# First weight blocks on ScalarE's DMA queue, with other buffers, copies, row loads and late states in a hybrid encoder layer

**Profiler page.** How to read it: one execution, slowest core, us unless ns; L and a number is a source line. 1 busy time by engine, 2 the same in 40 slices (tenths; PEclk the granted TensorE clock), 3 DMA queues, 4 the chain that set the end, 5 groups by cost and what they waited for, 6 DMA issues and landing times.

```text
span 833.3 us, 18489 instructions; the slowest of 8 cores (809.0 to 833.3 us)
## 1 busy us (share of the span) xinstructions
PE 702.1 (84%) x5707; PEld 400.1 (48%) x5785; DVE 503.9 (60%) x885; ACT 410.6 (49%) x838; POOL 472.8 (57%) x935
## 2 busy tenths in 40 slices
PE   1536899688988798979978997799998998998986
PEld 1524566433645565545654555556443443444432
DVE  3469879868478769956984745473743432333432
ACT  4667665556458668846783456446420120220220
POOL 0199999775999999999999999700000000000000
PEclk9998999899889999979998999999999999999998
DMA  6949358897155557447513282446502402403204
GB/s 198 221 146 189 33 68 122 149 131 115 17 87 78 115 72 106 77 92 96 86 52 117 86 186 84 139 140 215 216 1 70 133 1 78 125 0 127 76 1 151
DMA packets 108663, 87.45 MB, mean 105 GB/s; under 512 B 78336, under 2 KB 93016, under 8 KB 106712
## 3 DMA queue, kind: packets, MB, share of 16 engines
q1 hardware_dynamic: 80088, 65.27, 29.2%
q0 software_dynamic: 25504, 16.52, 16.8%
q10 hardware_dynamic: 2976, 4.49, 1.6%
HBM read 83.66 MB, written 33.54 MB: 141 GB/s over the span
## 4 chain that ended last, share of the span: by engine, by line
PE 65%; DVE 11%; ACT 7%; issue 7%; DMA 6%; SPq 2%; ACTq 0%; DVEq 0%
PE ps L312 65%; ACT PT L1239 2%; DVE SC L1306 2%; DVE xnb L1312 2%; DMA szb_d<-szb 2%; DVE ps L1306 1%; DMA wrow<-k_norm_w 1%; SPq L364 1%; DMA szr<-szb_d 1%; DMA ldt<-ssm_log_dt 1%; DVE nst L1319 1%; ACT rden L1217 1%; ACT rden L1216 1%; DVE qbf L1306 1%; DMA out<-xres 1%
## 5 line engine op out<-in xcount | busy, mean ns | idle before, releaser
L312 PE MATMUL ps<-WA,xnT 128*128 128x512 bf16 (+1 forms) x987 | 155.2, 309 | 24.5 <-DVE qbf L1306 18.1
L312 PEld LDWEIGHTS ps<-WA,xnT 128*128 128x128 bf16 x1024 | 79.2, 101 | 92.6 <-issue 46.2
L312 PE MATMUL ps<-xnT,wg 128*128 128x512 bf16 x502 | 115.0, 379 | 0.6
L1299 ACT ACTIVATE sga<-ps,bias 128x512 f32<-128x512 f32 x32 | 22.0, 688 | 139.0 <-PE ps L312 138.8
L1239 ACT ACTIVATE PT<-ps 128x1024 bf16<-128x1024 f32 (+2 forms) x64 | 61.2, 957 | 36.6 <-PE ps L312 36.6
L312 PEld LDWEIGHTS ps<-xnT,wg 128*128 128x128 bf16 x512 | 50.0, 98 | 60.7 <-issue 0.5
L1306 DVE TENSOR_TENSOR PT<-PT,s_band 128x1024 bf16<-128x1024 bf16 (+2 forms) x64 | 53.8, 840 | 37.5 <-ACT PT L1239 37.0
L312 PE MATMUL ps<-wo,mixT 128*128 128x512 bf16 x252 | 60.5, 402 | 11.0 <-DVE mixT L1306 10.8
L510 POOL TENSOR_TENSOR SX<-SUE,PRE 128x64 bf16<-128x64 f32 x127 | 68.9, 542 | 0.5 <-POOL NEWR L510 0.5
L312 PE MATMUL ps<-QKT 64*128 64x128 bf16 (+3 forms) x624 | 49.7, 286 | 21.5 <-ACT PT L1239 16.1
L510 POOL TENSOR_TENSOR PRE<-M,NEWR 128x128 f32<-128x128 f32 x127 | 63.8, 503 | 0.0
(11 more groups left out here) (191 smaller groups left out, 1485.4 us busy)
## 6 DMA issues: line engine op xcount, KB each, us to landing
xin<-x SPq DMA_DIRECT2D x16, 512.0 KB, 10.4
xres<-x SPq DMA_DIRECT2D x16, 512.0 KB, 4.1
out<-xres SPq DMA_DIRECT2D x16, 512.0 KB, 4.9
VA<-vtok SPq DMA_DIRECT2D x64, 64.0 KB, 3.2
wg_d<-w_in POOLq DMA_DIRECT2D x4, 1024.0 KB, 11.3
za_d<-zas ACTq DMA_DIRECT2D x16, 256.0 KB, 2.2
zal<-za_d SPq DMA_DIRECT2D x16, 256.0 KB, 3.3
wg<-wg_d SPq DMA_DIRECT2D x4, 1024.0 KB, 13.7
```

The lines of the kernel that those rows point to most:

```text
L312: return T.matmul(out, lhsT, rhs, start=start, stop=stop, skip_group_check=True)
L1299: A.activation(out=M.sga[n % 2][:], in_=pt[:], func=AF.Sigmoid, bias=M.bgate[:, k:k + 1]).then_inc(S(kind), 1)
```

**Old kernel.**

| what | before |
|---|---|
| median of 3 runs | 824.16 us |
| the profiled execution's own time | 834.73 us |
| its span (slowest core, core 6) | 833.3 us |
| spans of the 8 cores | 809.0 to 833.3 us |
| TensorE matmul busy | 702.1 us (84%) |
| VectorE / ScalarE / GpSimd busy | 503.9 / 410.6 / 472.8 us |
| mean granted TensorE clock, core 6 | 0.956 |

**Computes.**

```python
h = rms_norm(x, norm_w)
u_a, z_a, q, k, v, z_b, g = split(h @ w_in)        # w_in: 1024 x 6144
# attention branch: 8 slots, 3 dilated bands (window 128/512/2048, dilation 1/4/16)
q, k = rope_partial(rms_norm(q, q_norm_w)), rope_partial(rms_norm(k, k_norm_w))
attn = softmax-weighted sum over the 3 bands of dilated_band_attention(q, k, v)
y_b = (attn * silu(z_b)) @ w_proj_attn
# state-space branch: 32 groups, 64 complex states, both directions
y_s = gelu(bidir_s5(u_a, lam, log_dt, B, C, d))
val, gate = split(y_s @ w_glu + b_glu)
y_a = (val * sigmoid(gate) * silu(z_a)) @ w_proj_ssm
mix = sigmoid(g_a + b) * y_a + sigmoid(g_b + b) * y_b
out = x + mix @ w_out
```

**Modification.** The five loads of the first weight blocks go from SyncE's queue to ScalarE's, behind its parameter loads; the norm-weight rows and the rope table go out ahead of x tile 6. The z_b results have seven buffers instead of three. Of the copies of Bex, VectorE does four (9, 11, 13, 15) instead of eight, and ScalarE the rest. GpSimd issues part of its weight copies later, inside the scan, and from step 88 on computes only the odd states; VectorE writes the states of the last 40 steps in ten calls of late_states. The multiplications by szr move from the first four gelu steps of VectorE to steps 0, 9, 10 and 11, and some loads of the late part change their order.

```diff
+KD = 88
...
+BEXV = [9, 11, 13, 15]
...
-    M.NEWR = sb("NEWR", SCAN + 1536, [128, 8, 32, 2], F32)
+    M.NEWR = sb("NEWR", SCAN + 1536, [128, 16, 32, 2], F32)
+    M.EVP = sb("EVP", VA0 + 16384, [128, 4, 32, 2, 2], F32)
+    M.EVS = sb("EVS", TMP + 6656, [128, 4, 32, 2], F32)
...
-    M.szb = [sb("szb%d" % i, VA1 + 15232 + 1024 * i, [128, 512], BF16) for i in range(3)]
+    M.szb = [sb("szb%d" % i, a, [128, 512], BF16) for i, a in enumerate(
+        [VA1 + 15232 + 1024 * i for i in range(3)] + [P2_ + 4096 + 1024 * i for i in range(4)])]
...
-            load_wa0(Y, blk)
...
+            if blk == 1:
+                for k, nm in enumerate(("q_norm_w", "k_norm_w")):
+                    Y.dma_start(out=M.wqk[:, k, :], in_=dr[nm].unsqueeze(0).broadcast_to([128, 64])).then_inc(S("d_wqk"), 16)
+                for k, nm in enumerate(("q_norm_w", "k_norm_w")):
+                    for half in range(2):
+                        Y.dma_start(out=M.wrow[k:k + 1, 64 * half:64 * half + 64], in_=dr[nm].unsqueeze(0)).then_inc(S("d_wqk"), 16)
+                Y.dma_start(out=M.ropeb[:], in_=dr["c_rope"]).then_inc(S("d_wqk"), 16)
             if blk < 4:
                 load_x(5 + blk)
-        for blk, nm in enumerate(("q_norm_w", "k_norm_w")):
-            Y.dma_start(out=M.wqk[:, blk, :], in_=dr[nm].unsqueeze(0).broadcast_to([128, 64])).then_inc(S("d_wqk"), 16)
-        for blk, nm in enumerate(("q_norm_w", "k_norm_w")):
-            for half in range(2):
-                Y.dma_start(out=M.wrow[blk:blk + 1, 64 * half:64 * half + 64], in_=dr[nm].unsqueeze(0)).then_inc(S("d_wqk"), 16)
-        Y.dma_start(out=M.ropeb[:], in_=dr["c_rope"]).then_inc(S("d_rope"), 16)
...
+            if v == 0:
+                for n in range(2, 9):
+                    load_za(n)
+                Y.wait_ge(S("late_x"), 10)
+                Y.dma_start(out=M.wps[:], in_=wps_d).then_inc(S("d_wps"), 16)
+        for n in range(9, 16):
             load_za(n)
         for i in range(4):
             n = (0, 2, 1, 3)[i]
+            if i == 0:
+                Y.dma_start(out=M.wpa[:], in_=wpa_d).then_inc(S("d_wpa"), 16)
...
-                store_WA(2 + (n > 5), (n - 1) % 5) if n < 11 else w_in_cols(wza_d, 512, 512, "c_wa3")
+                if n % 2 == 1 and n < 10:
+                    store_WA(2, n // 2)
...
+            if k == 3:
+                w_in_cols(wza_d, 512, 512, "c_wa3")
+            if k in (7, 11, 15, 19, 23):
+                store_WA(3, (k - 7) // 4)
...
-            prd, tot, new = M.PRD[k % 2], M.SUM[k % 2], M.NEWR[:, i]
-            pre, toe, between = M.PRE[k % 2], M.SUE[k % 2], M.SX[:, :, :, 2 + 2 * k]
+            prd, tot, new = M.PRD[k % 2], M.SUM[k % 2], M.NEWR[:, i if k < KD else k % 16]
+            even = 0 < k <= KD
+            if even:
+                p = (k + k // KD) % 2
+                pre, toe, between = M.PRE[p], M.SUE[p], M.SX[:, :, :, 2 + 2 * k]
...
+            if k == KD + 1:
+                G.wait_ge(S("even_x"), KD)
+            elif k == KD + 8:
+                G.wait_ge(S("conv"), KD // 8)
+            elif k >= KD + 16 and k % 4 == 0:
+                G.wait_ge(S("late_x"), (k - KD - 16) // 4 + 1)
...
-                    T.wait_ge(S("conv"), 12 if blk == 0 else 16)
-                    T.wait_ge(S("even_x"), 95 if blk == 0 else 127)
+                    T.wait_ge(S("conv"), KD // 8)
+                    T.wait_ge(S("even_x"), KD)
+                    T.wait_ge(S("late_x"), 2 if blk == 0 else 10)
...
+        for blk in range(5):
+            load_wa0(A, blk)
...
-                if n >= 3:
-                    A.wait_ge(S("d_szb%d" % (n % 3)), 16 * (n // 3))
-                A.activation(out=M.szb[n % 3][:], in_=pt[:], func=AF.Silu).then_inc(S("zb"), 1)
-            elif kind == "bex" and n % 2 == 0:
+                if n >= 7:
+                    A.wait_ge(*szb_stored(n - 7))
+                A.activation(out=M.szb[n % 7][:], in_=pt[:], func=AF.Silu).then_inc(S("zb"), 1)
+            elif kind == "bex" and n not in BEXV:
...
+        for q in (10, 11, 12, 13):
+            A.wait_ge(*szb_stored(q))
...
+        def late_states(j):
+
+            k = KD + 4 * j
+            V.wait_ge(S("scan_x"), k + 4)
+            st = M.NEWR[:, k % 16:k % 16 + 4]
+            n = 4 if j < 9 else 3
+            V.tensor_copy(out=M.SX[:, :, :, 3 + 2 * k:10 + 2 * k:2], in_=st.rearrange("p s g r -> p g r s"))
+            if j:
+                V.wait_ge(S("late_x"), j)
+            else:
+                V.wait_ge(S("d_vin"), 768)
+            tt(M.EVP[:, 0:n], M.M8[:].unsqueeze(1).broadcast_to([128, n, 32, 2, 2]),
+               st[:, 0:n].unsqueeze(3).broadcast_to([128, n, 32, 2, 2]), ALU.mult).then_inc(S("late_p"), 1)
+            V.wait_ge(S("late_p"), 2 * j + 1)
+            tt(M.EVS[:, 0:n], M.EVP[:, 0:n, :, :, 0], M.EVP[:, 0:n, :, :, 1], ALU.add).then_inc(S("late_p"), 1)
+            V.wait_ge(S("late_p"), 2 * j + 2)
+            between = M.SX[:, :, :, 4 + 2 * k:4 + 2 * k + 2 * n - 1:2]
+            tt(between, between, M.EVS[:, 0:n].rearrange("p s g r -> p g r s"), ALU.add).then_inc(S("late_x"), 1)
...
+                if hp == 3 and 5 <= t < 20 and t % 2 == 1:
+                    late_states((t - 5) // 2)
...
-            elif kind == "gelu" and n < 4:
-                V.wait_ge(S("d_szr"), 16 * (n + 1))
-                tt(M.HB[n][:], M.HB[n][:], M.szr[:], ALU.mult).then_inc(S("hbz"), 1)
+            elif kind == "gelu" and n in (2, 6):
+                late_states(8 if n == 2 else 9)
+            elif kind == "gelu" and n in (0, 9, 10, 11):
+                v = n - 8 if n else 0
+                V.wait_ge(S("d_szr"), 16 * (v + 1))
+                tt(M.HB[v][:], M.HB[v][:], M.szr[:], ALU.mult).then_inc(S("hbz"), 1)
```

More of the change, by code:

```diff
@@ L278, in build @@
     M.CT = sb("CT", SCAN + 4608, [128, 2, 32, 16], F32)
-    M.BBk = sb("BBk", SCAN + 5120, [128, 2, 32, 16], BF16)
+    M.BBk = sb("BBk", SCAN + 5632, [128, 2, 32, 16], BF16)
     M.Kall = [sb("Kall%d" % i, VA0 + 1920 * i, [16, 4, 15, 16], BF16) for i in range(8)]
@@ L343, in freed, with szb_stored @@
         kind, n = ring[m]
-        if kind in ("bex", "ut"):
+        if kind == "bex":
+            return (S("bexv"), BEXV.index(n) + 1) if n in BEXV else (S("bex"), n + 1 - sum(b < n for b in BEXV))
+        if kind == "ut":
             return S(kind + "v" if n % 2 else kind), n // 2 + 1
         return S(kind), sum(key[0] == kind for key in ring[:m + 1])
+    def szb_stored(q):
+        i = q % 7
+        return S("d_szb%d" % i if i < 3 else "d_x%d" % (i - 3)), (0 if i < 3 else 64) + 16 * (q // 7 + 1)
     def proj_bank(n):
@@ L402, in v_orders @@
                 Y.wait_ge(S("ca"), NCA)
-                for i, n in enumerate((96, 80, 80)):
-                    Y.wait_ge(S("d_szb%d" % i), n)
+                for q in range(9, 16):
+                    Y.wait_ge(*szb_stored(q))
             for q in range(4):
@@ L433, in sync_program @@
             Y.wait_ge(S("zb"), q + 1)
-            Y.dma_start(out=szb_d[q % 4, :, 512 * (q // 4):512 * (q // 4) + 512], in_=M.szb[q % 3][:]).then_inc(S("d_szb%d" % (q % 3)), 16)
+            Y.dma_start(out=szb_d[q % 4, :, 512 * (q // 4):512 * (q // 4) + 512], in_=M.szb[q % 7][:]).then_inc(szb_stored(q)[0], 16)
         for hp in range(1, 4):
@@ L445, in load_za @@
             elif n == 10:
-                Y.wait_ge(S("conv"), 16)
+                Y.wait_ge(S("late_x"), 10)
             elif n == 14:
@@ L474, in sync_program @@
             Y.dma_start(out=M.szr[:], in_=szb_d[v]).then_inc(S("d_szr"), 16)
-        Y.dma_start(out=M.wps[:], in_=wps_d).then_inc(S("d_wps"), 16)
-        for n in range(2, 16):
+            if v == 0:
+                for n in range(2, 9):
+                    load_za(n)
+                Y.wait_ge(S("late_x"), 10)
+                Y.dma_start(out=M.wps[:], in_=wps_d).then_inc(S("d_wps"), 16)
+        for n in range(9, 16):
             load_za(n)
@@ L479, in sync_program @@
             n = (0, 2, 1, 3)[i]
+            if i == 0:
+                Y.dma_start(out=M.wpa[:], in_=wpa_d).then_inc(S("d_wpa"), 16)
             Y.dma_start(out=M.wg[n][:], in_=wg_d[i]).then_inc(S("d_wg%d" % n), 16)
-            if i == 1:
-                Y.dma_start(out=M.wpa[:], in_=wpa_d).then_inc(S("d_wpa"), 16)
         Y.dma_start(out=M.wo[:], in_=wo_d).then_inc(S("d_wo"), 16)
@@ L641, in odd_states @@
             G.tensor_copy(out=M.SX[:, :, :, 3 + 16 * b:18 + 16 * b:2],
-                          in_=M.NEWR[:].rearrange("p s g r -> p g r s")).then_inc(S("conv"), 1)
+                          in_=M.NEWR[:, 0:8].rearrange("p s g r -> p g r s")).then_inc(S("conv"), 1)
         prev = M.zst[:]
         for k in range(128):
-            if k == 10:
+            if k == 3:
+                w_in_cols(wza_d, 512, 512, "c_wa3")
+            if k in (7, 11, 15, 19, 23):
+                store_WA(3, (k - 7) // 4)
+            if k == 27:
                 rows(wglu_d, "w_glu", "c_late")
-            if k == 18:
+            if k == 32:
```

(51 more changed lines are left out.)

**Predicted.** Until about 50 us the transfer order on SyncE's queue was taken as the bound, then TensorE in most stretches. Gains of 8 + 4 + 3 = 15 us gave 809 us from 824, range 798 to 822.

**Outcome.** Run time went down by 0.5%.

The changed kernel takes 823.73 us in the median of 20 runs, beside 828.76 us for the kernel before in as many; the ratio is 0.995 (95% interval 0.9928 to 0.9972). Both medians also hold runs in which one die had a lower granted clock, and the ratio leaves these out. So the gain is about 4 us, where 15 were forecast.

The account below looks back on a forecast made before the run.

Parts of the forecast that it names:

- The step that failed: At the start: weights issued at 7 to 9 us and earlier norm-weight rows cut TensorE's waits for rows and tiles, about 8 us.
- The way to a slower kernel that the prediction named: ScalarE stalls issuing weights (8 us); VectorE, awaiting GpSimd's last states, delays last-pass masks (eight 2 us waits); near 834 us.
- Handing most copies of Bex: Early Bex copies moved to ScalarE remove most of TensorE's 4.7 us wait while VectorE was still multiplying, about 4 us.
- No multiplication by szr: Before the first GLU block: moving these multiplications away removes most of TensorE's 3.4 us wait on sgt, about 3 us.
- The late states fit into the last attention pass: Their added VectorE work falls mostly in the last attention pass, where VectorE was busy 32.9 of 60 us, so should fit.
- Nothing counted for the szb buffers and the lighter GpSimd work: Seven szb buffers and less GpSimd work move engines other than the bounding ones, so no gain was counted.

**Why the prediction was wrong.**

The main cause: moving the weight loads to ScalarE's queue and the norm-weight rows forward made the start later instead of earlier. The first projection starts at 56.1 us instead of 51.2 (medians of the eight cores), where a start about 8 us earlier had been forecast. With all first loads in the order of before, and every other part of the change kept, it starts at 50.6 us and the kernel takes 0.9876 of before (0.9822 to 0.993) instead of 0.995 (0.9928 to 0.9972); the two intervals barely touch. The move of the weight loads alone, made in the kernel before, costs time: 1.0072 (1.0032 to 1.0113). The move of the rows has a share too: with the weights alone put back on SyncE's queue and the rows still early, the changed kernel starts its first projection at 53.4 us and takes 0.9945 (0.9906 to 0.9985), no measurable gain.

**The step that failed: that the weights on ScalarE's queue and the earlier rows bring the start forward by about 8 us.** It failed in two ways.

- *The issue was counted as free.* The five loads were put at "some 7 to 9 us", but ScalarE needed from 8.0 to 19.4 us to issue them and did nothing else meanwhile. Its first activation came at 20.7 us instead of 11.8, although the x tiles had landed almost as early as before (the fourth at 14.9 us, 14.3 before). SyncE's fifth x load waits for a buffer that only a normalised tile frees, so it went out at 25.2 us instead of 16.3, and the four loads of Br (the raw B weights of the state-space branch) and the sixth x tile with it. The Trainium skill, page "DMA: Bandwidth & Descriptors", section "Issuing engines are not separate DMA queues", says that starting transfers on several engines at once will only save the time on the sequencer, "which is usually small relative to the DMA itself". The trace here agrees with the first half: with the weights on GpSimd's queue from 1.6 us on, the fourth x tile landed at 20.4 us instead of 14.3 and the first projection started at 55.3 us, still later than before the change. The second half holds here for a single load (0.6 to 3.7 us of issuing beside a median landing of 9.9 us), but the five together held ScalarE for 11.4 us.
- *The wait for the rows was counted as the time to be won.* TensorE's 6.2 us on the norm-weight rows, read on the slowest core, ended at 50.2 us, but on the same core the cast of the weights had ended only 1.3 us earlier, at 48.9 us:

```profile
45.93 3.00 DVE L1433 CAST WA<-WAf 128x1024 bf16<-128x1024 f32 x2
50.32 0.23 PE L773 MATMUL ps<-s_identf,wrow 2*128 2x2 f32 x1 [6.25 <-DMA wrow<-k_norm_w]
```

On the other seven cores of that execution the rows were not the last wait at all: the cast ended 1.5 to 4.9 us after the transpose that uses the rows had begun. With the rows earlier TensorE waited 4.8 us for the cast instead. The cast was not late for lack of weights: in the changed kernel they had landed by 26.3 us and the cast ended at 55.8. It stands in ScalarE's and VectorE's programs behind the work on the x tiles, and it follows the seventh: in all eight kernels profiled, on every core, it ended 16.0 to 18.4 us after that tile had landed. The seventh tile landed at 39.9 us instead of 34.0, because it is loaded behind the fifth, Br and the sixth, and in the change also behind the rows. With the four loads of Br issued ahead of the fifth x load (and the other first loads as before) the seventh tile landed at 28.9 us, the first projection started at 46.7 instead of 50.6, and the kernel took 0.9818 of before (0.9754 to 0.9883). The rows' new place is a cost of its own: with the weights back on SyncE and the rows still early the seventh tile lands 2.7 us later than with both as before, and the first projection starts 2.8 us later.

**The way to a slower kernel that the prediction named** was a stall of ScalarE while it issues, put at 8 us. That stall happened (8.9 us at the first activation, 4.9 at the first projection) and belonged into the sum; the kernel before already showed it on the other queue, where the issue of one norm-weight row, which waits for nothing, took SyncE 3.4 us:

```profile
33.53 3.44 SPq L381 DMA_DIRECT2D wqk<-q_norm_w  x1
```

Its second half, VectorE waiting for GpSimd's last states and holding back the masks, stayed small. VectorE waited for these states three times on the slowest core, 3.5 us in all (total, times, longest in the line below), but TensorE's wait for masked scores over the whole span stayed at 6.0 us (5.9 before). GpSimd's scan ended at 508 us instead of 531.

```profile
DVE SX L1538 <- POOL NEWR L526: 3.5, 3, 2.9
```

**Handing most copies of Bex (the transposed state-space input weights) to ScalarE, 4 us:** right. From the first transposes for Bex to the first chunk state the kernel before takes 16.4 us and the changed one 11.7; the other kernels agree, with 16.6 where this part is missing and 11.2 to 12.2 where it is there.

**No multiplication by szr (the z_b gate, read back) before the first GLU block, 3 us:** right. TensorE's wait for sgt (the sigmoid of the GLU gate) fell from 3.9 us to 1.0 in the median of the eight cores. The stretch from the first state-space output to the first branch projection, in which other parts of the change act too, took 77.5 and 81.3 us in the two kernels without these parts and 73.9 to 76.2 us in the six with them.

**The late states fit into the last attention pass:** right. VectorE's work from 440 to 500 us rose from 32.9 to 47.5 us, and the masked scores came no later.

**Nothing counted for the szb buffers and the lighter GpSimd work:** open. ScalarE's waits for stores of szb (the z_b results), 9.4 us on the slowest core, are gone. From the first chunk state to the first scores the changed kernel needs 41.0 us instead of 44.2, and all six kernels with these parts need 40.0 to 41.6; but the kernel before with only the weight loads moved, which has none of them, needs 41.6 too. The attention passes take 296.8 us instead of 300.3, but 296.7 in that same kernel and up to 301.5 with the parts, so this difference is not shown to come from the change.

Together: after the first projection the six kernels with the other parts of the change need 757.1 to 759.7 us and the two without them 766.6 to 768.1, so these parts save 7 to 11 us, where 4 + 3 = 7 had been counted; the 8 us at the start became 4.9 us lost. Within a spread of 2.6 us the rest is the same whatever the start was: what a start gains or loses is carried to the end. These sums rest on one profiled execution of each kernel.

**What to carry to other kernels.**

An engine that computes stands still until its queue has taken each transfer that it issues, and that is no small fixed time when other transfers are under way (here 11.4 and 16.3 us for the same five loads); keep such issues off an engine whose work is due at the start. Before a wait is counted as time to be won, look for the wait that ends next to it, on every core and not the slowest alone, and follow both back: here the cast of the weights hung on the seventh x tile, behind a slow load. Moving the slow loads that wait for nothing ahead of a load that waits for a buffer brought the start forward by 3.9 us with the weights on SyncE, but put it back by 1.6 us with the weights on ScalarE: such an order has to be tried together with the rest of the queue.

**What the runs showed of the hardware.**

The loads of Br (the raw B weights of the state-space branch) are the slow ones of the first stage: 128 KB each, into 16 partitions. In the kernel before the transfer engines were fully busy in both of the stretches below (us, busy us of PE, PEld, DVE, ACT and POOL, granted clock, share of the transfer engines, GB/s), but moved 99 GB/s while Br was landing and 315 GB/s after it. That the 16 partitions are the reason was not tried.

```profile
24.00:28.00 4.00, 0.69 (x7) 0.72 (x8) 2.85 (x4) 0.00 (x0) 0.00 (x0) 1.00 1.01 99
28.00:32.00 4.00, 3.19 (x31) 2.96 (x28) 0.00 (x0) 1.79 (x5) 0.00 (x0) 1.00 1.03 315
```

The time that an engine spends on issuing depends on what other queues have under way: the same five loads of 512 KB, issued back to back, held ScalarE for 11.4 to 13.1 us on the eight cores, and for 14.9 to 16.5 us when the four loads of Br went out on SyncE's queue just before. On SyncE's queue in the kernel before, one at a time between x loads, each of them took 0.4 to 0.7 us. With these loads given to GpSimd, three went out in 2.9 us, and 16.7 us passed before the fourth.
